# Claiming an expert's output banks as each first product comes, in a hybrid SSD, attention and expert trunk

## What was changed

In `output` the six claims of the `y` banks ahead of the first product are taken apart. In chunk 0 each piece claims its own banks just before its first product; in that chunk alone the pieces go in ascending order, as the banks do. The banks of absent pieces, and the second bank of a piece 64 wide, are claimed and passed on at once ahead of the turn in chunk 2. Lines behind it move down by two: L997 becomes L999, L1020 becomes L1022. No matmul, copy or DMA is added or left out.

```diff
             def output(e, pieces):
 
                 banks = {}
-                for i in range(NPIECE):
-                    for h in range(2):
-                        banks[i, h] = moe_fill(("y", i, h), e)
-                        if i >= len(pieces) or h >= halves(pieces[i][1]):
-                            pe.sem_inc(banks[i, h][1], 1)
                 for q in range(NDN):
                     if q == 2:
+                        for i in range(NPIECE):
+                            for h in range(2):
+                                if i >= len(pieces) or h >= halves(pieces[i][1]):
+                                    pe.sem_inc(moe_fill(("y", i, h), e)[1], 1)
                         turn_rest(e, pieces)
                     pe.wait_ge(*moe_landed(("d", q, 0), e))
                     wt = moe_part(("d", q, 0), 2)
-                    for i in reversed(range(len(pieces))):
+                    for i in (range(len(pieces)) if q == 0 else reversed(range(len(pieces)))):
                         w = pieces[i][1]
+                        if q == 0:
+                            for h in range(halves(w)):
+                                banks[i, h] = moe_fill(("y", i, h), e)
                         for f in (2 * q, 2 * q + 1):
```

## The computation

```python
logits = einsum('td,de->te', t, w_router)
top_logit, top_e = top_k(logits, 2)
gates = softmax(top_logit)
...
out = (silu(xb @ wg[e]) * (xb @ wu[e])) @ wd[e]      # 1024 -> 2816 -> 1024, per expert
y = zeros_like(t).at[tok_sorted].add(out[dest] * gate_sorted)
```

## Baseline

| what | value |
| --- | --- |
| three runs: lowest, median, highest | 2237.62, 2242.91, 2244.11 us |
| the profiled execution, its time | 2237.95 us |
| the profiled execution, its span | 2236.1 us |
| mean granted TensorE clock in it | 0.967 |
| expert stage in it (from the first gate turns to the end) | 1185 to 2236 us |
| experts 0 to 7 start at about | 1185, 1395, 1511, 1626, 1757, 1950, 2067, 2146 us |

### Its profile

The page is one execution under the profiler, slowest core; times in us unless marked ns, Lnnn a source line. Parts: engine busy times, 40 slices in busy tenths (PEclk is TensorE's granted clock), DMA queues, the critical chain, the costliest instruction groups (busy, mean ns, idle before and its releaser), DMA issues.

```text
span 2236.1 us, 28066 instructions
## 1 busy us (share of the span) xinstructions
PE 2082.0 (93%) x12187; PEld 1345.6 (60%) x12187; DVE 500.8 (22%) x1148; ACT 394.4 (18%) x843; POOL 49.1 (2%) x26
## 2 busy tenths in 40 slices
PE   5999977899999999887988999999999999999996
PEld 2554547785555588554784454949544785494552
DVE  2530135211000000175331101212031210211322
ACT  2221211202000000443121110202011111021321
POOL 0000123100000000000000000000000000000000
PEclk9999998999999999996979999999999999999999
DMA  9544430033554630400142554988978565497997
GB/s 334 200 150 163 138 94 1 6 108 113 182 195 151 197 99 26 153 26 21 54 171 99 195 190 138 342 280 320 303 239 287 170 226 192 131 361 260 369 389 306
DMA packets 221753, 412.48 MB, mean 184 GB/s; under 512 B 8656, under 2 KB 79791, under 8 KB 221359
## 3 DMA queue, kind: packets, MB, share of 16 engines
q1 hardware_dynamic: 218526, 409.35, 52.9%
q10 hardware_dynamic: 3088, 1.06, 0.2%
HBM read 407.59 MB, written 2.79 MB: 184 GB/s over the span
## 4 chain that ended last, share of the span: by engine, by line
PE 73%; DVE 4%; DMA 2%; issue 1%; ACT 1%; POOLq 0%; POOL 0%; ACTq 0%; DVEq 0%
PE bank L904 22%; PE bank L997 13%; PE bank L650 10%; PE bank L471 7%; PE bank L668 5%; PE bank L928 2%; PE bank L1020 2%; DMA arena<-in_moe_w_down_dram 2%; PE bank L875 2%; PE bank L409 1%; PE bank L441 1%; PE bank L740 1%; PE bank L739 1%; DMA arena<-in_moe_w_up_dram 1%; PE bank L715 1%
## 5 line engine op out<-in xcount | busy, mean ns | idle before, releaser
L904 PE MATMUL bank<-ring,HTXN 128*32 128x128 f32 (+3 forms) x4352 | 404.2, 395 | 1.3 <-DMA ring<-in_moe_w_up_dram 0.5
L904 PEld LDWEIGHTS bank<-ring,HTXN 128*32 128x32 f32 (+2 forms) x4352 | 291.4, 122 | 102.7 <-issue 69.7
L1080 ACT ACTIVATE arena<-bank 128x512 f32<-128x512 f32 (+3 forms) x352 | 161.6, 527 | 707.6 <-PE bank L997 244.5
L997 PE MATMUL bank<-ring,arena 128*64 128x512 f32 (+2 forms) x640 | 229.5, 599 | 14.9 <-DVE arena L1812 9.2
L650 PE MATMUL bank<-HTXN,ring 128*128 128x384 f32 x704 | 231.7, 490 | 2.7 <-DVE HTXN L1420 2.7
L471 PE MATMUL bank<-ring,HTXN 128*128 128x512 f32 (+4 forms) x624 | 197.8, 479 | 3.7 <-DVE HTXN L1420 2.7
L650 PEld LDWEIGHTS bank<-HTXN,ring 128*128 128x128 f32 x704 | 133.6, 191 | 94.8 <-issue 5.5
L997 PEld LDWEIGHTS bank<-ring,arena 128*64 128x64 f32 (+2 forms) x640 | 80.5, 157 | 152.7 <-issue 140.4
L1808 DVE TENSOR_TENSOR arena<-arena,bank 128x512 f32<-128x512 f32 x120 | 76.2, 682 | 422.1 <-PE bank L904 422.1
L471 PEld LDWEIGHTS bank<-ring,HTXN 128*128 128x128 f32 x624 | 115.0, 192 | 82.4 <-issue 72.4
L1359 ACT ACTIVATE arena<-bank 128x512 f32<-128x512 f32 x120 | 64.1, 598 | 363.3 <-PE bank L904 363.3
(11 more groups left out here) (215 smaller groups left out, 1640.2 us busy)
## 6 DMA issues: line engine op xcount, KB each, us to landing
ring<-in_moe_w_gate_dram SPq DMA_DIRECT2D x64, 1024.0 KB, 5.4
ring<-in_moe_w_up_dram SPq DMA_DIRECT2D x64, 1024.0 KB, 5.2
ring<-in_moe_w_down_dram SPq DMA_DIRECT2D x64, 1024.0 KB, 7.7
ring<-in_w_mod_dram SPq DMA_DIRECT2D x24, 2048.0 KB, 12.3
arena<-in_moe_w_gate_dram SPq DMA_DIRECT2D x24, 1024.0 KB, 5.8
arena<-in_moe_w_up_dram SPq DMA_DIRECT2D x24, 1024.0 KB, 6.5
arena<-in_moe_w_down_dram SPq DMA_DIRECT2D x24, 1024.0 KB, 7.1
ring<-in_w_in_dram SPq DMA_DIRECT2D x10, 2048.0 KB, 9.2
```

What stands on the lines that cost most here:

```text
L904: last = mm(bank[row:row + rows_, col:col + cn], slots_of(k, i, at, rows_), wt[:, c0:c0 + cn], start=(k == 0 and col == 0), stop=(k == KT ...
L997: last = mm(out, act_of(f, i, w), wt[:, f % 2, 512 * h:512 * h + 512], start=(f == 0), stop=(f == FT - 1))
L1080: return act_fn(out, in_, ACT.Copy)
```

## On the chip

The edit hardly moved the run time (-0.41%).

Eight runs of each kernel: 2232.74 us median with the change (2226.15 to 2237.83) against 2241.64 before (2237.61 to 2245.08). The ratio is 0.9959, with a 95% interval of 0.9941 to 0.9976. That is 9.2 us, between 5.4 and 13.2; 7.9 were forecast, a ratio of 0.9965. The time and its range held.

The account below looks back on a forecast made before the run. TensorE, busy 2082.0 of 2236.1 us, bounds the kernel; time is won where it stands still or the weights' transfers end last. 7.9 gained, 0 lost: 2242.91 - 7.9 = 2235.0 us, range 2229.0 to 2241.5.

Parts of the forecast that it names:

- The six claims become two: Ahead of the first output product: idle time plus 0.08 each goes, 7.9 us gained in experts 0 to 5.
- The piece order counted at 0: Chunk 0 of two-piece experts: reversing the order costs and gains 0, with ends of 0.7 gained and 0.7 lost.
- The moved pairs counted at 0: Ahead of the chunk-2 turn: 22 wait-and-increment pairs in experts 0 to 5 cost 0, at most 5.9 us.
- the ceiling of 0.27: Upper bound in us per moved pair ahead of chunk 2, 5.9 in all; bookkeeping rival 2240.9 us, chance 0.12.
- the busy hidden stage: Evidence for free pairs: TensorE busy 62.84 of 63.00 us in a hidden stage holding 28 such pairs.
- the forecast that VectorE's copies of absent banks move by 6 us: In the output stage: VectorE copies absent banks about 6 us later than at 1461.36, hidden.
- Experts 6 and 7 counted at 0: Last two experts: the weights' stream sets the end, so 0 gained; rival 3.2 us more, 2231.8, chance 0.06.
- The transfers follow TensorE in experts 0 to 5: Weights' queue gains what TensorE gains, nothing lost; rival of gain lost to transfers, 2242.9 us, chance 0.08.
- The clock: Around the wait ahead of the first product: granted clock is 1.00, so removing idle time returns no clock.

Follow-up runs that it names:

- the early pairs: 20 pairs of a long-satisfied wait and an increment added ahead of the first output product, against the kernel with the change; 2245.52 us, one run.

## Looking back

### Why the prediction was right, and where it missed

- **The six claims become two.** Right. No wait of the output products is left in experts 0 to 5, and the kernel with the absent banks claimed first again shows that the absent pieces' claims made it. The term was 7.4 of idle time and 0.5 of overlap; experts 1, 2 and 3 gave 1.55, 1.48 and 1.78 for idle times of 1.4 to 1.55.
- **The piece order counted at 0.** A term mis-sized: it is worth 0.33 in a two-piece expert (0.35 by chunks 0 and 1 of expert 0), and there are two. With 0.66 more, the 7.9 become 8.6, the low end of what the trace shows.
- **The moved pairs counted at 0.** The value was right, a reason for it was not. The prediction said that by the time TensorE comes to them every bank has long been freed and only their issue can cost. In fact, in a one-piece expert, the sequencer comes to them no later than 1.1 us after the first product's start and still waits for bank 3: VectorE's third multiply ends at 1457.90, and the copy that the increments release starts 0.28 later. It does so 5.6 us ahead of the array. A pair takes 0.157 us, under the ceiling of 0.27, so it is not free: the busy hidden stage, on which the 0 was rested, could not tell a free pair from a hidden one. The Trainium skill's remark on separate semaphore instructions (Perfetto Trace Analysis, Identifying Dependency Chains) was thus worth 0.63 us per expert on the sequencer and nothing on the array. With that goes the forecast that VectorE's copies of absent banks move by 6 us; they start 1.3 us after the first product in expert 1 and 4.8 in expert 4.
- **Experts 6 and 7 counted at 0.** Right, by the two kernels with the change in some experts only.
- **The transfers follow TensorE in experts 0 to 5.** Right: L904 and L999 have no wait for a DMA there, and experts 0 to 5 kept their gain.
- **The clock.** The row ahead of the prediction showed 1.00 around the gap, and experts 1 to 3 gained what the gap was, within 0.3 us. The Trainium skill (TensorE: Matmul & The Clock Gate, Part 1) has the clock fall to half after idling. Where the early pairs made the gap longer this was seen in one expert and not in the other: behind 1.7 us of idle time in expert 4 the granted clock was 0.57 over 3 us, behind 1.9 us in expert 0 it was 1.00 over 4 us. So the length of the gap alone doesn't tell what it costs here.

What stays open is why the sequencer's lead at the first product is nearly 3 us in a one-piece expert and 1 in a two-piece one. The instructions ahead of it are shorter there (the last hidden columns, L929 in that kernel, 128 columns wide in place of 256 for the second piece). An estimate from the chain above: 3.1 us before the first product some 10 records of L929 (0.22 us each) and the 6 of the turns stood before the array in expert 1, some 7 (0.055 us each) and 8 in expert 4. That is 16 and 15 records, so a queue that holds a fixed number of instructions would fit both; no run varied that alone, and it is not shown.

### What to carry to other kernels

Read a wait's owner, not its line: a claim made early for a buffer that nothing needs yet holds back all that stands behind it, and an in-order list of claims should follow the order of first use. Waits and increments on TensorE are not free (0.157 us a pair here), but its sequencer ran ahead of its array by 5.6 us behind long products, nearly 3 and 1 elsewhere; so put them behind long products, where they vanish as long as they fit the lead. And ask of each gain whether the stage is bound by the engine or by the stream: the same kind of wait was worth its length in six experts and nothing in two.

### What the runs showed of the hardware

TensorE's clock at the experts' start differs from run to run. Expert 0 took 210.1 to 210.3 us in three traces with the old wait, 207.9 to 209.1 in four without it, and 215.0 to 216.0 in four more of either kind (the two kernels left had pairs added, 218.4 and 226.1). In the kernel with the absent banks first, whose expert 0 took 215.95, and last in the kernel before (210.31):

```profile
1185.50:1190.50 5.00, 5.00 (x25) 4.45 (x26) 0.00 (x0) 1.36 (x3) 0.00 (x0) 0.50 0.02 3
1190.50:1195.50 5.00, 5.00 (x26) 5.00 (x25) 0.69 (x1) 0.60 (x1) 0.00 (x0) 0.50 0.00 0
1195.50:1200.50 5.00, 5.00 (x21) 4.48 (x21) 0.95 (x3) 1.88 (x2) 0.00 (x0) 0.50 0.00 0
...
1190.00:1195.00 5.00, 5.00 (x41) 4.56 (x41) 1.37 (x3) 2.48 (x3) 0.00 (x0) 1.00 0.00 0
```

After about 10 us without work for TensorE (the wait of L850 for its own issue) the granted clock stays at 0.50, the lower level, for the 15 us shown though the engine is busy throughout; in the kernel before it was back at 1.00 from 1190, 5 us after expert 0's start. Why is open. That is 5 to 6 us that come and go, more than half of what the change is worth, while experts 1 to 4 of one kind of kernel agree between traces to 0.1 or 0.2. A change of this size is better read from such stretches than from whole times.
